# A row projection beside a linear recurrence's gates and levels, with weight buffers in the caches' place and strips for 32-row tiles

### What is the reference?

```python
def even_project(x, pos, lb, w_in):                       # w_in: 1024 x 3352
    h = x @ w_in
    hq, hf, hi, hg, nq, ncmp, nslc, nwin, ngate = jnp.split(h, np.cumsum(EVEN_SPLITS)[:-1], axis=-1)
    f = lb + (1.0 - lb) * jax.nn.sigmoid(hf.astype(jnp.float32))
    hg_q = jax.nn.silu(hq.astype(jnp.float32)).reshape(B, T, HG_HEADS, HG_DK)
    hg_k = 1.0 - f
    hg_lf = jnp.log(f)
    hg_v = hi.astype(jnp.float32).reshape(B, T, HG_HEADS, HG_DV)
    ...
def hgrn2_chunk(S0, q, k, v, lf):                         # decays by cumulative sums of lf
    ...
def even_finish(...):
    ...
    cat = jnp.concatenate([o.reshape(B, T, -1), nsa.reshape(B, T, -1)], axis=-1).astype(dtype)
    return cat @ w_out
...
        yp = layer_norm(ALPHA * yp + mp, ln_mix_g[layer], ln_mix_b[layer])
        ys = layer_norm(ALPHA * ys + ms, ln_mix_g[layer], ln_mix_b[layer])
        yp = layer_norm(ALPHA * yp + peer_ffn(yp, peer_w_q[layer], peer_sub_keys[layer], peer_u[layer], peer_v[layer]),
                        ln_ffn_g[layer], ln_ffn_b[layer])
```

### What was edited?

The columns are projected first. The row projection then runs in one `together` block with the gates, the levels and the transposed keys, which become stages with ticks (their work is unchanged but for the cross product, which moves to banks 4 and 5); its PSUM banks shrink from eight to two (6 and 7), it goes tile by tile instead of half by half, and its weight ring and the columns' one lie in the memory of the three caches. The caches are therefore loaded and gathered only in the block after, with the recurrence's outputs, and those who read them wait for each cache apart. For the 32-row tile the row projection and the output sums no longer make products of 512 columns on 32 rows of PSUM: four products on a quarter of the columns each go to the four strips of 32 partitions, and four copies gather them.

```diff
@@ together
+        @block.gpsimd
+        def _(pool):
+            for stages in chains:
+                for stage in stages:
+                    if "gpsimd" in stage.parts:
+                        stage.parts["gpsimd"](pool)
@@ transposes(..., waits=())
+        for sem, n in waits:
+            pe.wait_ge(sem, n)
@@ project_rows
-        for half in range(2):
-            for t in tiles:
-                ticks += [[("multiply", j, half, t, sub)] for sub in range(2)]
         for t in tiles:
+            ticks += [[("multiply", j, half, t, sub)] for half in range(2) for sub in range(2)]
             ticks[-1].append(("leave", jobs.index((j, t))))
+    stage.weights = [0.4 if tick[0][3] == 2 else 1.0 for tick in ticks]
...
-            sp.wait_ge(half_done, n_t * (i - slots + 1))
+            sp.wait_ge(half_done, 2 * n_t * loads[i - slots][0] + 2 * n_t - 1 + loads[i - slots][1])
...
-                    for c in (2 * sub, 2 * sub + 1):
+                    n = widths[j] // 4
+                    for c, q in [(2 * sub + c, q) for c in range(2) for q in range(4)] if t == 2 else ():
+                        last = nc.tensor.matmul(k.bank(banks[i % nb])[NS * q:NS * (q + 1), 0:n], k.xT[:, 4 * half + c, SMP],
+                                                wbuf[:, load % slots, c, n * q:n * (q + 1)],
+                                                start=(half == 0 and c == 0), stop=(half == 1 and c == 3), skip_group_check=True)
+                    for c in (2 * sub, 2 * sub + 1) if t < 2 else ():
...
-                    eng.wait_ge(half_done, 2 * n_t * j + n_t + i % n_t + 1)
-                    copy(out(j, t), k.bank(banks[i % nb])[0:ROWS[t], 0:widths[j]]).then_inc(done, 1)
+                    eng.wait_ge(half_done, 2 * (i + 1))
+                    n = widths[j] // 4
+                    for q in range(4) if t == 2 else ():
+                        last = copy(out(j, t)[:, n * q:n * (q + 1)], k.bank(banks[i % nb])[NS * q:NS * (q + 1), 0:n])
+                    if t < 2:
+                        last = copy(out(j, t), k.bank(banks[i % nb])[0:ROWS[t], 0:widths[j]])
+                    last.then_inc(done, 1)
@@ project_out_and_norm, tensor, vector, scalar
+                for q in range(4 if t == 2 else 0):
+                    last = nc.tensor.matmul(bank(n, 0)[NS * q:NS * (q + 1), 0:256], catT[:, 2 * i + h, SMP],
+                                            w[:, i % slots, h, 256 * q:256 * (q + 1)],
+                                            start=(i == 0 and h == 0), stop=(i == pieces - 1 and h == 1), skip_group_check=True)
-                for c in range(2):
+                for c in range(0 if t == 2 else 2):
...
+            if t == 2:
+                dve.wait_ge(gathered, 1)
+                mixed = z[0:r, :]
...
+            nc.vector.memset(k.pad[:, :], 0.0).then_inc(normed, 1)
...
+            if t == 2:
+                act.wait_ge(used, pieces * (n + 1) if by_tile else pieces)
+                if n:
+                    act.wait_ge(normed, n)
+                for q in range(4):
+                    last = nc.scalar.copy(z[0:NS, 256 * q:256 * (q + 1)], bank(n, 0)[NS * q:NS * (q + 1), 0:256])
+                last.then_inc(gathered, 1)
@@ recurrence
+        gate_stage = Stage(k, 5)
...
+        places = [(n, t) for n in range(len(LEVELS) + 1) for t in lanes(n)]
+        level_stage = Stage(k, len(places) + 2)
...
-        alone(k, transposes(k, "hg_keys", [
+        keys_turned = transposes(k, "hg_keys", [
             ([key[:, c, cols(t)] for c in range(C4)], keyT[0:ROWS[t], t, :].rearrange("p (c x) -> p c x", x=128))
-            for t in range(TILES)]))
+            for t in range(TILES)], (0, 1, 2, 3))
+        together(k, "hg_rows", ([lasting(gate_stage, 16), lasting(level_stage, 80), lasting(keys_turned, 6)], [lasting(rows, 102)]),
+                 [(rows, "sync")])
...
-        together(k, "hg_nsa", (chain, beside), [(norm_stage, "sync")] + ...
+        together(k, "hg_nsa", (chain, [cache_loads] + beside), [(cache_loads, "sync"), (norm_stage, "sync")] + ...
@@ SparseCaches
+        both = k.sbuf("cache", [128, 3, DEC_B, NPG, 256], ctx=ctx)
+        self.all = both[:, :, :, :, :].rearrange("p a b n c -> p (a b n c)")
...
+    def load_stage(self, k, a):
+        stage = Stage(k, 0)
...
+                sp.dma_start(self.rows["win"][:, b], a["cache_win_kv"][0, b].rearrange("(n p) x h d -> p n (x h d)", p=128))\
+                  .then_inc(self.window_in, 16)
...
-                      .then_inc(self.gathered, 16)
+                      .then_inc(self.gathered[n], 16)
@@ SparseAttention.prepare
-            self.caches.wait(sp)
+        turn = transposes(k, "nsa", groups, (6, 7), waits=((self.caches.gathered["slc"], 16 * DEC_B * NPG),
+                                                           (self.caches.window_in, 16 * DEC_B)))
...
+            pe.wait_ge(self.caches.pe_in, 16)
+            pe.wait_ge(self.caches.gathered["cmp"], 16 * DEC_B * NPG)
@@ first_mixer
-                wbuf = k.sbuf("even_w", [128, 4, 4, 512], ctx=load)
-                wbuf_T = k.sbuf("even_wT", [128, 2, 8, 256], ctx=load)
...
-                alone(k, transpose_x(k, "x0"), following=(rows,))
-                alone(k, caches.stage(k, state_inputs, a), rows, following=(columns,))
-                alone(k, columns)
+            wbuf = caches.all[:, 0:8192].rearrange("p (s c n) -> p s c n", s=4, c=4)
+            wbuf_T = caches.all[:, 8192:12288].rearrange("p (s c n) -> p s c n", s=2, c=8)
...
+            rows = project_rows(k, "even", w_in[:, 1024:], widths, out, wbuf, banks=(6, 7))
+            columns = project_cols(k, "even_T", w_in, 1024, hT, wbuf_T)
+            alone(k, transpose_x(k, "x0"), following=(columns,))
+            alone(k, caches.index_stage(k, state_inputs, a), columns, following=(rows,))
```

More of the change, by code:

```diff
@@ L373, with transposes @@
 SIDE_BANKS = tuple(range(2, 8))
-def transposes(k, name, groups, banks=ALL_BANKS, loads=(), early=False):
+def transposes(k, name, groups, banks=ALL_BANKS, loads=(), early=False, waits=()):
     nc, nb = k.nc, len(banks)
@@ L484, in _ @@
                         pe.wait_ge(landed[load % slots], 16 * (load // slots + 1))
-                        if half == 0 and i >= nb:
+                        if half == 0 and i >= nb and sub == 0:
                             pe.wait_ge((v_out, s_out)[(i - nb) % 2], (i - nb) // 2 + 1)
-                    for c in (2 * sub, 2 * sub + 1):
+                    n = widths[j] // 4
[4 more added lines that the diff above has]
+                    for c in (2 * sub, 2 * sub + 1) if t < 2 else ():
                         last = nc.tensor.matmul(k.bank(banks[i % nb])[0:ROWS[t], 0:widths[j]], k.xT[:, 4 * half + c, cols(t)],
@@ L864, in project_out_and_norm @@
     row_landed, used, variance, rooted = [k.sem(name, n) for n in ("rows_landed", "w_used", "variance", "rooted")]
+    gathered, normed = k.sem(name, "quarters_out"), k.sem(name, "tile_normed")
     n_t, pieces = len(tiles), KC // 2
@@ L917, in _ @@
         for n, t in enumerate(tiles):
-            dve.wait_ge(used, pieces * (n + 1) if by_tile else pieces)
             r = ROWS[t]
             b = banks[2 * n]
-            mixed = k.ps[0:r, b:b + 2, :].rearrange("p a b -> p (a b)")
+            if t == 2:
+                dve.wait_ge(gathered, 1)
+                mixed = z[0:r, :]
+            else:
+                dve.wait_ge(used, pieces * (n + 1) if by_tile else pieces)
+                mixed = k.ps[0:r, b:b + 2, :].rearrange("p a b -> p (a b)")
             k.dve_steps(nc.vector.scalar_tensor_tensor(z[0:r, :], k.x[0:r, t, :], ALPHA, mixed, ALU.mult, ALU.add))
@@ L1199, in load, with recurrence @@
             sp.dma_start(self.state[:, c, :, :], state[0, :, 2 * c:2 * c + 2].rearrange("b h k v -> (h k) b v")).then_inc(self.landed, 16)
-def recurrence(k, h, hT, inputs, fin, norm_g, state_prompt, state_sample, beside):
+def recurrence(k, h, hT, inputs, fin, norm_g, state_prompt, state_sample, rows, beside, cache_loads):
     nc, step = k.nc, k.dve_steps
@@ L1225, in recurrence @@
         keyT = k.sbuf("hg_keyT", [128, TILES, 512], ctx=ctx)
[L1227 to L1264, removed]
@@ new lines, in recurrence, with _ @@
+        gate_stage = Stage(k, 5)
+        @gate_stage.on("tensor")
+        def _(pe):
+            pe.wait_ge(inputs.landed, 16 * inputs.loads)
+            nc.tensor.transpose(k.bank(0)[:, 0:12], inputs.gamma[:, :], k.c("ident")[0:12, 0:12]).then_inc(s["gamma_turned"], 1)
+            for _ in range(gate_stage.ticks):
+                yield
+        @gate_stage.on("scalar")
+        def _(act):
+            nc.scalar.activation(sg[:, :, :], hT[:, :, :], ACT.Sigmoid).then_inc(s["sigmoid"], 1)
+            yield
+            act.wait_ge(s["bounds_diff"], 1)
+            nc.scalar.activation(small[:, 16:28], small[:, 16:28], ACT.Exp).then_inc(s["bounds_exp"], 1)
+            for _ in range(gate_stage.ticks - 1):
+                yield
@@ new lines, in _ @@
```

(167 more changed lines are left out.)

### What did one profiled run look like?

One profiled execution on the slowest core, in us unless ns is written; L12 is line 12 of the kernel. 1 busy time (PEld: TensorE's weight loads), 2 busy tenths in 40 slices (PEclk: granted clock), 3 DMA queues, 4 the chain that ended last, 5 costly groups with the idle time before them and its releaser, 6 DMA issues. The chain is left out here.

```text
span 2452.7 us, 19362 instructions
## 1 busy us (share of the span) xinstructions
PE 1861.0 (76%) x5795; PEld 892.8 (36%) x5795; DVE 1463.7 (60%) x3324; ACT 556.1 (23%) x1740; POOL 717.8 (29%) x612
## 2 busy tenths in 40 slices
PE   8968789885778778858698778588875587866665
PEld 3456546472323222223243233333321365522221
DVE  0045541237787776476658854763894554646975
ACT  0010131001223222133222321421331221212222
POOL 4000000001454453233334432232441222223442
PEclk9986556887999999988899989888997767778988
DMA  8210000702999999989999999889999978889997
GB/s 283 81 35 19 20 0 1 240 1 99 421 421 421 421 420 401 416 349 399 414 421 410 389 421 361 347 333 415 402 384 392 348 309 309 326 335 406 390 392 294
DMA packets 152162, 750.86 MB, mean 306 GB/s; under 512 B 22093, under 2 KB 54745, under 8 KB 72057
## 3 DMA queue, kind: packets, MB, share of 16 engines
q0 software_dynamic: 84480, 608.21, 61.3%
q1 hardware_dynamic: 67576, 141.41, 15.8%
HBM read 743.96 MB, written 5.60 MB: 306 GB/s over the span
## 5 line engine op out<-in xcount | busy, mean ns | idle before, releaser
L2200 PE MATMUL ps<-uv,diag 128*128 128x512 f32 (+1 forms) x1880 | 969.3, 656 | 284.9 <-ACT diag L2176 219.4
L2090 POOL DMA_INDIRECT uv<-in_experts_dram,slots x576 | 687.2, 1193 | 1672.1 <-PE ps L2200 1026.4
L2108 DVE CUSTOM_DVE_ANT_0 uv<-uv,x 128x1024 f32<-128x1024 f32 x512 | 623.0, 1226 | 312.1 <-DMA uv<-in_experts_dram,slots 254.9
L2200 PEld LDWEIGHTS ps<-uv,diag 128*128 128x128 f32 (+1 forms) x1880 | 348.5, 198 | 823.7 <-issue 468.0
L2154 ACT ACTIVATE gelu<-dot 128x2 f32<-128x2 f32 x288 | 58.6, 203 | 1104.9 <-DVE dot L2108 1104.7
L2176 ACT ACTIVATE diag<-const,wgt 128x128 f32<-128x128 f32 (+1 forms) x470 | 165.0, 387 | 9.4
L2163 ACT ACTIVATE wgt<-gate,gelu 128x1 f32<-128x1 f32 x576 | 138.0, 287 | 38.6 <-SPq L2306 15.4
L2122 DVE SCALAR_TENSOR_TENSOR acc<-uv,wgt,acc 128x1024 f32<-128x1024 f32 x101 | 129.5, 1282 | 1.4 <-ACT wgt L2163 1.4
L2108 DVE CUSTOM_DVE_ANT_0 uv<-uv,xs 128x1024 f32<-128x1024 f32 x64 | 78.0, 1225 | 76.5 <-DMA uv<-in_experts_dram,slots 75.2
L488 PE MATMUL ps<-even_w,xT 128*128 128x512 f32 (+3 forms) x240 | 98.3, 565 | 0.6 <-PEq L274 0.6
L565 PE MATMUL ps<-last_w,xT 128*128 128x512 f32 x160 | 76.4, 619 | 14.0 <-DMA last_w<-in_odd_w_in_dram 12.0
(11 more groups left out here) (419 smaller groups left out, 1910.5 us busy)
## 6 DMA issues: line engine op xcount, KB each, us to landing
sample_cache<-in_cache_dil_kv_dram SPq DMA_DIRECT2D x64, 256.0 KB, 10.4
first_w<-in_odd_w_in_dram SPq DMA_DIRECT2D x12, 1024.0 KB, 11.0
last_w<-in_odd_w_in_dram SPq DMA_DIRECT2D x12, 1024.0 KB, 13.3
sample_cache<-in_odd_w_in_dram SPq DMA_DIRECT2D x12, 1024.0 KB, 17.4
uv<-in_experts_dram,slots POOLq DMA_INDIRECT x576, 11.4
even_w<-in_even_w_in_dram SPq DMA_DIRECT2D x8, 1024.0 KB, 8.1
uv<-in_peer_w_q_dram SPq DMA_DIRECT2D x8, 1024.0 KB, 12.0
first_w<-in_peer_w_q_dram SPq DMA_DIRECT2D x8, 1024.0 KB, 10.2
```

The lines of the kernel that those rows point to most:

```text
L2090: self.k.nc.gpsimd.indirect_dma_start(out=self.uv[:, s % RING, :], out_offset=None, in_=self.table, in_offset=bass.IndirectOffsetOnAxis(ap ...
L2108: ins = nc.vector.tensor_tensor_reduce(self.uv[:, s % RING, 0:D], self.uv[:, s % RING, 0:D], x, 1.0, 0.0, ALU.mult, ALU.add, self.dot[:, g ...
L2200: last = nc.tensor.matmul(k.bank(c)[0:m, :], self.diag[:, s % RING, 0:m], self.uv[:, s % RING, D + 512 * c:D + 512 * (c + 1)], start=(j == ...
```

### What were the times without the change?

| | |
|---|---|
| Time before, median of 3 runs | 2461.01 us (2448.82 to 2463.87) |
| Time of the profiled execution | 2454.54 us |
| Span of the profile | 2452.7 us |
| Mean granted clock of TensorE | 0.852 |
| TensorE matmul busy | 1861.0 us (76%) |
| VectorE busy | 1463.7 us (60%) |
| ScalarE busy | 556.1 us (23%) |
| GpSimd busy | 717.8 us (29%) |
| HBM traffic | 306 GB/s over the span |

### Did it help?

Faster: a run takes 2.5% less time than it did.

The changed kernel takes 2391.07 us (median of 4 runs, 2383.81 to 2398.31) against 2454.91 us for the kernel before in the same comparison: a ratio of 0.9745, 95% interval 0.9712 to 0.9777. Measured a second time, as one of the experiments, the same kernel took 2400.41 us: 0.9789 (0.9760 to 0.9817). The change is faster by 52 to 64 us. The forecast was 2416 us, with 2395 as the lower bound.

A forecast was written before the change was run, and what follows sets the result against it. It took TensorE's sum, about 124 us, to bound the shared block. Terms of minus 27, 10, 5, 3, 2 and plus 2 us summed to minus 45 us, so 2416 us, range 2395 to 2440.

The forecast's parts named there:

- The strips in the row projection: Row projection's 32-row tile, a third of 240 passes, about 33 us: shorter strips should save about 10 us.
- Gates, levels and keys beside the row projection: From 16.4 to 207 us: running these beside the rows takes 163 us with the columns instead of 190, minus 27 us.
- stalls: In the shared block: 6 us added to TensorE's sum of about 124 us, where chains drain.
- The feared stop at each level step: In the shared block: TensorE, in order, stops for VectorE at all 22 level steps, 2 us each.
- The output sums in strips: Third tile of about 13.7 us shrinks until the second tile's norm binds: 5 us; sample tile perhaps 3, half hidden.
- A clock that stays up longer after the block: The clock, 0.54 in the idle gates, should stay up a little longer: 2 us saved.
- State loads ahead of the third column piece: At the columns: state loads now stand ahead of the third column piece, costing 2 us.
- The late gathers: After the rows: 32 gathers at 1.25 us, 40 us, hidden because pooling needs them some 38 us into the next block.
- the forecast's way to slower: TensorE stops at all 22 level steps, then for late gathers (40 us): about 2490 us; chance of slower 0.04.

### Why the prediction missed the size

The main cause of the measured gain: all of it arises before the recurrence's outputs begin (207.7 us before, 151.6 and 149.5 us in two traces after). Three steps from kernel to kernel account for it. Four products side by side ("strips") for the 32-row tile of the row projection, put alone into the kernel before, shortened that projection by 22.5 us (98.3 to 75.8), and the outputs began at 184.9 us. The rest of the change without the overlap, the row projection in a block of its own, brought them to 178.8 us: 6 us, of which 3.5 lie in the row projection and 2.5 in the gates, levels and keys; these two kernels differ in the order of the stages, the row projection tile by tile, the banks, the memory of the weights and the place of the cache loads, which no run took apart. The overlap of the row projection with gates, levels and transposed keys then brought them to 149.5 us: 29.3 us. Taken the other way round, the changed kernel without the strips needed 123.4 us for the shared block instead of 101.5, again 22 us.

- **The strips in the row projection, forecast as 10 us, measured as 22: this is the step that failed, by its size and not its mechanism.** The tile took about 31 us before (64 passes of 0.43 us, 16 of 0.23) and 9.0 to 10.0 us in strips. The forecast looked at the last tile's queries, 64 passes in strips of 512 columns in 12.7 us, and gave no sum that leads from there to 10 us: as it stands, that row prices the whole tile at about 14 us (its columns are worth 73 such passes), a saving of 17. And the row was slow itself:

```profile
2209.20 1.06 PE L635 MATMUL ps<-sample_w,xT 128*32 128x512 f32 x8 [1.07 <-DMA sample_w<-in_peer_w_q_dram]
2214.16 1.93 PE L635 MATMUL ps<-sample_w,xT 128*32 128x512 f32 x8 [3.90 <-DMA sample_w<-in_peer_w_q_dram]
```

  Eight passes took 1.06 us in some places and up to 1.94 in most others, with waits for weights between them (14 us in all) and a mean granted clock of 0.74 from 2198 to 2236 us. The same kind of strips stood elsewhere in the trace of the kernel before, at the full clock:

```profile
L804 PE MATMUL ps<-uv,xT 128*32 128x512 f32 x64 | 7.1, 594 | 0.0
```

  That is 64 passes in 7.1 us, which prices the whole tile at 8 us. The Trainium skill has the same effect: "TensorE: Matmul & The Clock Gate", section "Measured speedup vs the span model", states 2.38 times for three column tiles of 32 rows at 512 columns. The four tiles here, at 128 and 70 columns, gave 31 over 10, or 3.1 times; the measurement agrees in kind.
- **Gates, levels and keys beside the row projection, forecast as 27 us from TensorE's sum: right in its mechanism, too small by 9.** The forecast, before any strips, was 33 us of columns, 124 of TensorE's work in the block and 6 of stalls, 163 instead of 190. With the strips of the row projection left out, the outputs began at 171.6 us, 36.1 earlier than before: 32.0 us of columns and a block of 123.4, of which TensorE worked 121.0. So TensorE's sum does set the block, and the stalls mostly did not come. With the strips TensorE is busy for 97.7 of 101.5 us and never waits for VectorE between two levels, because one tile's levels lie 6.0 us or more apart and VectorE needs some 2 us for one. The feared stop at each level step did not come. (VectorE's 53 of 75 us, which the forecast read as the levels', include 27 us of the next stage; up to that stage it is 39.4 of 47.7.)
- **The output sums in strips, forecast as 5 us in the first layer and 3 in the second, half hidden behind weights: seen in both stages, not resolved in the time.** In the first layer the third tile's norm begins 39.0 to 40.9 us after the sums did with strips, and 44.2 to 46.7 us after without. In the second the products fell from 16.9 to 5.3 us, and the waits ahead of them, nearly all for weights, rose from 8.2 to 13.6 us, which leaves about 6 us. With the old products put back in both layers the time did not move measurably (2398.4 against 2400.4 us).
- **A clock that stays up longer after the block, forecast as 2 us: wrong.** The clock was 1.00 up to the block's end, but the first 16 short products of the outputs then already took 1.82 us, against 1.08 us before. The stage with the outputs has 0.54 after and 0.53 before, and took 97.5 us instead of 94.1.
- **State loads ahead of the third column piece, forecast as 2 us lost: not seen.** From the first column product to the next block's first product it was 32.0 us before, 32.0 to 32.1 in four traces after and 33.6 in one.
- **The late gathers, forecast as hidden: right.** The last was issued at 192.8 us; the transposes that read its pages start at 234 us, and from 184 to 245 us TensorE waited for VectorE and ScalarE only, 8 us in all. (In the forecast's way to slower, 44 us of stops and 40 of gathers on 2416 make 2500 rather than 2490.)
- **What no term held:** 10 us of the first block's gain were given back before the output sums in the first pair of traces, 7 in the second. Both lean on the single trace of the kernel before: from the outputs to the output sums it took 240 us, and the six other traces 247 to 250, also that of the kernel before with the strips alone (249). So the change isn't shown to cost this.

With 22 us for 10 the forecast would have been 2404 us, and with 36 for 27 as well 2395, between the two measurements of 2391 and 2400 us.

That the measured gain is 64 us in one comparison and 52 in the other stays open: from the first experts' routing to the end the traces of six kernels took 1901 to 1917 us, in no order that follows the edits. It stays open too why the parts were worth less in time than in their stages: 18.6 us for the overlap's 29.3, 13.8 us for the strips' 22 when they are left out, and 17 us for them alone.

### What carries over to other kernels?

Price a packed or stripped product from a row that ran at the clock that the new place will have, and compare two rows of the same shape before using one (here 12.7 and 7.1 us for the same 64 passes); then write out the sum that leads from the row to the term, which the 10 us lacked. When a stage bound by one engine shares a block with a chain that alternates between two, the sum of the bound engine's work is a good forecast as long as its slices leave the other engine time for its step (here 6.0 us or more for some 2). And read a gain in an early stage at that stage's end, since a long stage behind it varied by more than some of the parts.

### What did the runs show of the hardware?

Four products on 32 rows each, written to the four strips of 32 PSUM partitions, ran side by side at the full clock also in float32 and with only 128 columns: 64 passes in 1.95 us, 30 ns for one, so 120 ns for the four that do the work of one pass of 512 columns on 32 rows, which took 430 ns. Passes of 70 columns gained somewhat less: 32 took 0.69 us, against 1.08 us for 32 of 128 columns, 64% of the time for 55% of the columns. With gates, levels and rows interleaved TensorE kept 2.4 GHz for the whole 101.5 us; the gates and levels in a block without the rows had a mean granted clock of 0.70.
